# Two-layer hybrid trunk on one core: the order of the first loads, and the first normalisation

### Which function is being tuned?

```
m = silu(cond) @ w + b                       # w: 1024 x 6144; cond is c_ctx for prompt, c for sample
shift, scale, gate, ... = split(m, 6)
y = x * rsqrt(mean(x * x) + EPS) * norm_w
h = y * (1 + scale) + shift                  # modulate
z, xbc, dtr, q, k, v = split(h @ w_in)       # input projection of the even layer
dt = softplus(dtr + dt_bias)                 # 32 columns of w_in: the step sizes of the scan
```

### Which lines change?

Six edits. (1) SP issues the two halves of x first on its own queue, ahead of the `ada0` chunks. (2) ACT issues the identity first, then c and c_ctx (semaphore `c_in`), the one constant that the sum of squares needs (`mean_in`), and then the other eight row loads. The other constants and the two initial states of the scan are issued only after ACT's part of the first norm. (3) PE turns x first, then the 16 rows of c and c_ctx; the other rows are turned after the sums of squares. (4) POOL waits for `mods` before it issues its 26 loads, and the five that dt needs have a semaphore of their own, `dt_in`. (5) DVE multiplies x by the inverse root ahead of the modulation, in eight steps of 256 tokens. When the scale is there, DVE does scale and shift for the prompt (eight steps) and ACT for the sample (eight steps), each in one instruction. (6) The dt projection stands behind chunk 0 of `in0`; PE waits for the other small loads only after all the projections, and DVE's two copies of d_skip stand behind the convolution. The diff, cut to what matters:

```
@@ SP
+            sp.dma_start(xtok[:, 0, :], A["x_prompt"][0]).then_inc(S("x_in"), 16)
+            sp.dma_start(xtok[:, 1, :], A["x_sample"][0]).then_inc(S("x_in"), 16)
             for k in range(KT):
                 ada_load(0, k)
@@ POOL
             pool.memset(xpf, 0.0).then_inc(S("pad_zero"), 1)
-            load(wdt[:, :, :], w_in[0][:, 2560:2592].rearrange("(k p) n -> p k n", p=P))
...
+            pool.wait_ge(S("mods"), 1)
+            load(wdt[:, :, :], w_in[0][:, 2560:2592].rearrange("(k p) n -> p k n", p=P), "dt_in")
+            load(dtb[:, 0:16], spread(A["dt_bias_fwd"][0], 16), "dt_in")
+            load(dtb[:, 16:32], spread(A["dt_bias_bwd"][0], 16), "dt_in")
+            load(alog[:, 0:16], spread(A["a_log_fwd"][0], 16), "dt_in")
+            load(alog[:, 16:32], spread(A["a_log_bwd"][0], 16), "dt_in")
@@ PE
             pe.wait_ge(S("ident_in"), 16)
-            pe.wait_ge(S("rows_in"), 160)
-            turn(ps[:, 0, 0:P], rows[:, 0, :])
-            turn(ps[:, 0, P:P + 106], rows[0:106, 1, :], 106).then_inc(S("rows_turned"), 1)
             pe.wait_ge(S("x_in"), 32)
...
+            pe.wait_ge(S("c_in"), 32)
+            turn(ps[:, 6, 0:16], rows[0:16, 1, :], 16).then_inc(S("c_turned"), 1)
+
+            def turn_rows():
+                pe.wait_ge(S("rows_in"), 128)
+                turn(ps[:, 5, 0:P], rows[:, 0, :])
+                turn(ps[:, 5, P:P + 106], rows[0:106, 1, :], 106).then_inc(S("rows_turned"), 1)
@@ PE, project
+                        if n == ("in0", 0) and m == 0:
+                            wait_h(0, k)
@@ PE, projections
+                    if l == 0 and j == 0:
+                        dt_project()
@@ PE
-            def even():
-                pe.wait_ge(S("small_in"), SMALL)
+            def dt_project():
+                pe.wait_ge(S("dt_in"), DT_SMALL)
                 for s in range(NS):
                     for k in range(KT):
-                        wait_h(0, k)
                         last = mm(pe, ps[:, 0, T + 32 * s:T + 32 * s + 32], hT[:, k, tk(s)], wdt[:, k, :], k == 0, k == KT - 1)
                 last.then_inc(S("dt_raw"), 1)
+
+            def even():
                 projections(0)
+                pe.wait_ge(S("small_in"), SMALL)
+                pe.wait_ge(S("consts_in"), 32)
@@ PE
-            pe.wait_ge(S("consts_in"), 16)
+            pe.wait_ge(S("mean_in"), 16)
             norm(0)
+            turn_rows()
             pe.wait_ge(S("csilu"), 2)
@@ ACT
             load(cst[:, IDENT:IDENT + 1, :], A["consts"][:, IDENT:IDENT + 1, :], "ident_in")
-            load(cst[:, IDENT + 1:, :], A["consts"][:, IDENT + 1:, :], "consts_in")
-            load(xtok[:, 0, :], A["x_prompt"][0], "x_in")
-            load(xtok[:, 1, :], A["x_sample"][0], "x_in")
-            act.wait_ge(S("feat_ready"), 1)
+            load_row(CVEC, A["c"][0].rearrange("(r p) -> r p", p=P), "c_in")
+            load_row(CCTX, A["c_ctx"].rearrange("(r p) -> r p", p=P), "c_in")
+            load(cst[:, MEAN_D:MEAN_D + 1, :], A["consts"][:, MEAN_D:MEAN_D + 1, :], "mean_in")
+            load_row(BADA, A["b_ada"].rearrange("l (r p) -> (l r) p", p=P))
...
+            act.wait_ge(S("c_ready"), 1)
@@ ACT, norm
+                if i == 0:
+                    act.wait_ge(S("scale0"), 1)
+                    act.wait_ge(S("x_normed"), KT)
+                    for k in range(KT):
+                        act.activation(hT[:, k, tk(1)], hT[:, k, tk(1)], ACT.Identity, bias=mods[:, 0, k, 1:2], scale=mods[:, 0, 8 + k, 1:2]).then_inc(S("h_ready"), NS)
+                    load(cst[:, ONES:MEAN_D, :], A["consts"][:, ONES:MEAN_D, :], "consts_in")
+                    load(cst[:, MEAN_V:, :], A["consts"][:, MEAN_V:, :], "consts_in")
+                    for d, name in enumerate(("state_ssd_fwd", "state_ssd_bwd")):
+                        load(W(2)[:, d * D:(d + 1) * D].rearrange("p (i n) -> p i n", i=8),
+                             A[name][0, 0].rearrange("(i a) q n -> (a q) i n", a=2), "h0_in")
@@ DVE, ahead of norm
+            dve.wait_ge(S("c_turned"), 1)
+            dve.tensor_copy(feat[:, CVEC:CVEC + 16], ps[:, 6, 0:16]).then_inc(S("c_ready"), 1)
@@ DVE, norm
                 if i == 0:
+                    for k in range(KT):
+                        tt(hT[:, k, :], xT[:, k, :], rstd[:, 0, :], ALU.mult).then_inc(S("x_normed"), 1)
+                    dve.wait_ge(S("rows_turned"), 1)
+                    step(dve.tensor_copy(feat[:, 0:P], ps[:, 5, 0:P]))
+                    step(dve.tensor_copy(feat[:, CONVW:234], ps[:, 5, CONVW:234]))
+                    dve.memset(zero, 0.0).then_inc(S("set_up"), 1)
                     ada_copy(0)
                     ada_add(0)
+                    dve.wait_ge(S("scale0"), 1)
+                    dve.wait_ge(S("x_normed"), KT)
+                    for k in range(KT):
+                        ts(hT[:, k, tk(0)], hT[:, k, tk(0)], mods[:, 0, 8 + k, 0:1], mods[:, 0, k, 0:1], ALU.mult, ALU.add).then_inc(S("h_prompt"), 1)
+                    return
```

More of the change, by code:

```diff
@@ L376, in build, with load @@
         O_STEPS = 6
-        SMALL = 16 * (7 + 8 + 2 + 1 + 4)
+        DT_SMALL = 16 * 5
+        SMALL = 16 * (2 + 8 + 2 + 1 + 4)
         @block.gpsimd
         def _(pool):
-            def load(dst, src):
-                pool.dma_start(dst, src).then_inc(S("small_in"), 16)
+            def load(dst, src, name="small_in"):
+                pool.dma_start(dst, src).then_inc(S(name), 16)
             def spread(src, n):
@@ L416, in _ @@
             pool.wait_ge(S("conv_done"), CONV_TILES)
-            pool.wait_ge(S("consts_in"), 16)
+            pool.wait_ge(S("consts_in"), 32)
             for n in range(4):
@@ L471, in wait_h @@
                 pe.wait_ge(S("h_ready"), (i * KT + k + 1) * NS)
+                if i == 0:
+                    pe.wait_ge(S("h_prompt"), k + 1)
             def project(n, b, by_token):
@@ L929, in load @@
                 act.dma_start(dst, src).then_inc(S(name), 16)
[L931 to L941, removed]
@@ L942, in _, with load_row @@
-            load(cst[:, IDENT:IDENT + 1, :], A["consts"][:, IDENT:IDENT + 1, :], "ident_in")
-            load(cst[:, IDENT + 1:, :], A["consts"][:, IDENT + 1:, :], "consts_in")
-            load(xtok[:, 0, :], A["x_prompt"][0], "x_in")
-            load(xtok[:, 1, :], A["x_sample"][0], "x_in")
-            act.wait_ge(S("feat_ready"), 1)
+            load(cst[:, IDENT:IDENT + 1, :], A["consts"][:, IDENT:IDENT + 1, :], "ident_in")
+            def load_row(lo, src, name="rows_in"):
+                load(rows[lo % P:lo % P + src.shape[0], lo // P, :], src, name)
@@ new lines, in _ @@
+            load_row(CVEC, A["c"][0].rearrange("(r p) -> r p", p=P), "c_in")
+            load_row(CCTX, A["c_ctx"].rearrange("(r p) -> r p", p=P), "c_in")
+            load(cst[:, MEAN_D:MEAN_D + 1, :], A["consts"][:, MEAN_D:MEAN_D + 1, :], "mean_in")
+            load_row(BADA, A["b_ada"].rearrange("l (r p) -> (l r) p", p=P))
+            load_row(NMIX, A["norm_mix_w"].rearrange("l (r p) -> (l r) p", p=P))
+            load_row(NFFN, A["norm_ffn_w"].rearrange("l (r p) -> (l r) p", p=P))
+            load_row(CONVW, A["conv_w"][0].rearrange("t (r p) -> (t r) p", p=P))
@@ L947, in _ @@
+            load_row(CONVB, A["conv_b"][0].rearrange("(r p) -> r p", p=P))
+            load_row(SSDN, A["ssd_norm_w"][0].rearrange("(r p) -> r p", p=P))
+            load_row(GLAN, A["gla_norm_w"][0].rearrange("(r p) -> r p", p=P))
+            load_row(FINN, A["final_norm_w"].rearrange("(r p) -> r p", p=P))
+            act.wait_ge(S("c_ready"), 1)
             act.wait_ge(S("csp_zero"), 1)
@@ L949, in _ @@
             act.activation(csp[:, :, 1], feat[:, CVEC:CVEC + KT], ACT.Silu).then_inc(S("csilu"), 1)
-            for d, name in enumerate(("state_ssd_fwd", "state_ssd_bwd")):
-                load(W(2)[:, d * D:(d + 1) * D].rearrange("p (i n) -> p i n", i=8),
-                     A[name][0, 0].rearrange("(i a) q n -> (a q) i n", a=2), "h0_in")
             def norm(i):
@@ L962, in norm @@
                 act.activation(rstd[:, 0, :], ps[:, 0, 0:T], ACT.Sqrt, bias=eps[:, :]).then_inc(S("rms"), 1)
-                if i < 4:
+                if i == 0:
+                    act.wait_ge(S("scale0"), 1)
[7 more added lines that the diff above has]
+                             A[name][0, 0].rearrange("(i a) q n -> (a q) i n", a=2), "h0_in")
+                elif i < 4:
                     l, c = i // 2, 24 * (i % 2)
                     for k in range(KT):
-                        act.wait_ge(S("h_scaled"), i * KT + k + 1)
+                        act.wait_ge(S("h_scaled"), (i - 1) * KT + k + 1)
                         for s in range(NS):
@@ L1165, in _ @@
                 dve.memset(pref[:, i:i + 1], float(4 - i)).then_inc(S("set_up"), 1)
-            dve.wait_ge(S("rows_turned"), 1)
             dve.memset(lr[:, :], 1.0).then_inc(S("set_up"), 1)
-            dve.memset(zero, 0.0).then_inc(S("set_up"), 1)
```

(10 more changed lines are left out.)

9 lines of the change are left out of this document (1 added, 8 removed).

### What does the profiler show before the change?

The page is one execution under the profiler, slowest core; times in us unless marked ns, Lnnn a source line. Parts: engine busy times, 40 slices in busy tenths (PEclk is TensorE's granted clock), DMA queues, the critical chain, the costliest instruction groups (busy, mean ns, idle before and its releaser), DMA issues.

```text
span 1177.7 us, 12269 instructions
## 1 busy us (share of the span) xinstructions
PE 1024.6 (87%) x5342; PEld 649.7 (55%) x5342; DVE 273.2 (23%) x537; ACT 197.0 (17%) x396; POOL 33.6 (3%) x34
## 2 busy tenths in 40 slices
PE   0699998874399789999999699977898899999995
PEld 0388886453277564444444378755686545555533
DVE  0246003634500430000000310037145210000003
ACT  0120113333300321000000220122003200000002
POOL 5000101200000000000000000000000000000000
PEclk9879999988789889999999999987987899999998
DMA  9656665620046819999999736741726499999970
GB/s 307 223 189 205 216 213 191 214 72 1 0 162 244 334 57 408 424 425 425 424 425 425 247 108 206 249 188 36 285 72 250 166 410 424 425 424 425 425 335 36
DMA packets 75535, 303.06 MB, mean 257 GB/s; under 512 B 5261, under 2 KB 40855, under 8 KB 44631
## 3 DMA queue, kind: packets, MB, share of 16 engines
q1 hardware_dynamic: 67232, 294.67, 64.4%
q10 hardware_dynamic: 7479, 6.74, 1.8%
q0 software_dynamic: 768, 0.83, 0.4%
HBM read 298.81 MB, written 3.41 MB: 257 GB/s over the span
## 4 chain that ended last, share of the span: by engine, by line
PE 74%; issue 11%; DVE 7%; ACT 4%; DMA 3%; POOL 1%; ACTq 1%; POOLq 0%; DVEq 0%
PE ps L285 71%; PE ps L433 3%; DMA xtok<-in_x_sample_dram 2%; ACT wide L1039 1%; POOL xpad L422 1%; ACT xtok L1103 1%; DVE rstd L1202 1%; DMA ring<-in_w_ada_dram 1%; DVE tiny L1336 1%; ACTq L929 0%; DVE zs L1310 0%; POOLq L104 0%; ACT L962 0%; DVE wide L1356 0%; DVE xpad L1404 0%
## 5 line engine op out<-in xcount | busy, mean ns | idle before, releaser
L285 PE MATMUL ps<-ring,wide 128*64 128x512 f32 x768 | 168.1, 593 | 0.0
L285 PE MATMUL ps<-hT,ring 128*128 128x256 f32 x640 | 143.7, 385 | 0.0
L285 PEld LDWEIGHTS ps<-hT,ring 128*128 128x128 f32 x640 | 122.3, 193 | 25.4 <-ACT zs L1069 2.5
L285 PEld LDWEIGHTS ps<-ring,wide 128*64 128x64 f32 x768 | 54.8, 137 | 108.0 <-issue 107.7
L285 PE MATMUL ps<-wide 128*128 128x256 f32 (+3 forms) x512 | 81.9, 328 | 5.7 <-DVE wide L1292 2.3
L285 PEld LDWEIGHTS ps<-wide 128*128 128x128 f32 (+1 forms) x512 | 67.1, 175 | 27.2 <-issue 13.6
L285 PE MATMUL ps<-wide,xtok 128*128 128x128 f32 x512 | 63.3, 285 | 4.0 <-ACT xtok L1103 4.0
L1527 DVE TENSOR_TENSOR wide<-wide,ps 128x512 f32<-128x512 f32 x16 | 16.7, 1046 | 214.3 <-PE ps L285 214.3
L285 PEld LDWEIGHTS ps<-wide,xtok 128*128 128x128 f32 x512 | 61.8, 201 | 4.6 <-issue 4.6
L1188 DVE COPY ev<-ps 128x512 f32<-128x512 f32 x6 | 4.1, 690 | 254.4 <-PE ps L285 156.8
L285 PE MATMUL ps<-qT,wide 128*64 128x512 f32 x128 | 58.4, 598 | 1.4 <-ACT wide L1126 1.4
(11 more groups left out here) (251 smaller groups left out, 1041.1 us busy)
## 6 DMA issues: line engine op xcount, KB each, us to landing
ring<-in_w_gate_exp_dram SPq DMA_DIRECT2D x64, 1024.0 KB, 13.1
ring<-in_w_ada_dram SPq DMA_DIRECT2D x48, 1024.0 KB, 6.5
ring<-in_w_up_exp_dram SPq DMA_DIRECT2D x32, 1024.0 KB, 15.4
ring<-in_w_in_even_dram SPq DMA_DIRECT2D x16, 1024.0 KB, 5.6
zs<-in_w_up_exp_dram SPq DMA_DIRECT2D x16, 1024.0 KB, 15.8
yatt<-in_w_up_exp_dram SPq DMA_DIRECT2D x16, 1024.0 KB, 17.8
qT<-in_w_down_exp_dram SPq DMA_DIRECT2D x16, 1024.0 KB, 10.6
xpad<-in_w_down_exp_dram SPq DMA_DIRECT2D x16, 1024.0 KB, 12.6
```

The lines of the kernel that those rows point to most:

```text
L285: return pe.matmul(out, lhsT, rhs, start=first, stop=last, skip_group_check=shared)
```

### How long did it take before?

| | |
|---|---|
| median of three runs | 1175.55 us (1175.34 to 1179.53) |
| the profiled execution | 1179.51 us, span 1177.7 us |
| PE busy | 1024.6 us (87%) |
| PE weight loads busy | 649.7 us (55%) |
| DVE / ACT / POOL busy | 273.2 / 197.0 / 33.6 us |
| mean granted PE clock | 0.933 |
| DMA | 303.06 MB, 257 GB/s over the span |

### Faster or slower?

Run time went down by 2.4%.

The changed kernel takes 1147.93 us (median of four runs, 1147.33 to 1148.85); the kernel before took 1175.86 us beside it (1175.34 to 1179.53). The ratio is 0.9757, 95% interval 0.9737 to 0.9776: 27.9 us faster by the medians, where 26.8 was forecast. The profiled executions are further apart: 1179.51 and 1147.33 us, spans 1177.7 and 1145.5, 32.2 us.

The account below looks back on a forecast made before the run. PE carries 74% of the chain, delayed at the head by late x and identity loads. Head 24.9, norm 1.05 and dt 2.2, less wait 1.3, gave 26.8 us off 1175.55: 1149 us, range 1143 to 1159.

Parts of the forecast that it names:

- Landing of x: Start of kernel: x and identity, heading their queues, land at 6.3 instead of 32.5 us; gain 26.2 us (17.4 to 26.6).
- From x to the first product: First transpose to first modulation product: old 10.4 us plus 1.3, so it starts at 18.0 instead of 42.91; 24.9 gained.
- The modulation: First product to end of the last stays 10.9 us, relative to PE; tail to the scale stays 3.2 us.
- The clock: Chunk 0 of the projection: clock again 0.75 on the mean, so it keeps 9.56 us; bounds 6.8 and 13.6.
- The dt projection: Behind dense chunk 0 it runs at 2.4 GHz, bound by weight loads: 6.1 us instead of 8.3, gain 2.2.
- The new wait: Behind chunk 0, PE waits at dt_in for POOL's last dt load, landing at 43.5: cost 1.3 us (0 to 8.6).
- The sum: Whole kernel: 24.9 + 1.05 + 2.2 - 1.3 = 26.8 us gained, taken off the median 1175.55: 1148.8.
- A: Dt loads late: PE stalls behind chunk 0 by up to 8.6 us instead of 1.3; about 1156 us; chance 0.14.
- D: Five dt loads served one after the other: stall 34.7 instead of 1.3 us, 1182 us; chance 0.03.
- B: Head late: rows or identity land late, ada starts 3 to 9 us later; 1152 to 1158 us; chance 0.10.
- C: Clock doesn't drop: chunk 0 takes 6.8 us, last modulation chunk and turn 1.9 less; 1144 us; chance 0.10.
- E: x still shares the engines with six chunks, landing near 27 instead of 6.3; about 1170 us; chance 0.03.

Follow-up runs that it names:

- The run with the two extra buffers: Changed kernel with the seventh and eighth modulation chunk in two buffers free at the start, so SP issues all eight at once: 1145.76 us, ratio to before 0.9730.
- thin fill: Changed kernel with unread identity-times-x products on PE behind the sixth, seventh and eighth modulation chunk and the turn: 1150.54 us.
- the last experiment of the section on the head: Changed kernel with those unread PE products, and the dt projection one chunk later, behind chunk 1 of in0: 1144.24 us, ratio to before 0.9728.

### Why was the prediction right, and where its steps were off?

The time was forecast at 1149 and came at 1147.9. By its steps, in the times of the profiled execution:

| step | predicted | measured |
|---|---|---|
| PE's first transpose | 6.3 | 5.93 |
| first modulation product | 18.0 | 16.84 |
| first product to end of the eighth chunk | 10.9 | 11.7 |
| to the scale | 3.2 | 3.1 |
| scale to first projection matmul | 0.55 | 0.68 |
| chunk 0 | 9.56 | 8.97 |
| wait for the dt loads | 1.3 | 0.20 |
| dt projection | 6.1 | 3.6 |
| chunk 1 starts | 49.7 | 45.15 |

**Landing of x** was right: a load at the head of a queue lands like the earlier trace rows's first chunk. The upper bound, the identity's old 14.3 us, is what x got again on ACT's queue (14.1 and 14.9 us).

**From x to the first product** was 0.8 us too long. 0.3 of it is the turning of the rows, taken at its old 0.65, where PE was through in 0.35. The other 0.5 is most of the 0.65 that was added for the copy of c and two silu: from the first transpose to the sums of squares it took 5.25 us, before 5.09. The zero for late rows held, with nothing to spare.

**The modulation** was called relative to PE and unchanged. That failed by 0.8 us: PE is now so early that the stream binds. The prediction had the numbers for it (the sixth chunk at 21.4, PE wanting it at 22.5) and stopped there. Its cover of 1.1 us was also a slip: a chunk of 1024 KB is 1.05 MB in the unit of the 376 GB/s, so x and six chunks with the small loads are 7.64 MB and land at 22.3, 0.2 us ahead of PE. As it came, PE was 1.2 us earlier, the sixth was there at 21.64 and each further one 2.5 us behind it, whatever PE does. The run with the two extra buffers shows this.

**The clock.** A low clock in chunk 0 was expected and was there (0.79 on the mean, before 0.74). The fill shows what PE did in either case. In the changed kernel PE had been busy 2.13 of the 5 us ahead of the eighth chunk, and the grant fell to 0.50. With the thin fill it had been busy 4.21 of them, and the grant stayed at 1.00 through chunk 0. The Trainium skill's rule (TensorE: Matmul & The Clock Gate, Part 1) is that the low clock is the default and activity releases it; this pair of traces agrees.

**The dt projection** is the term that was mis-sized most: 6.1 us predicted, 3.6 measured. I took the mean duration of a weight load, 0.19 us, as the pace of a load and its matmul. In the changed kernel the mean duration of such a load is 192 ns again, yet 32 of them pass in 3.65 us, 0.114 each: the recorded durations overlap each other. The duration of an instruction in a pipeline isn't its spacing; the spacing is what a sum wants. The gain was 4.7 us, not 2.2.

**The new wait** was called at 1.3 and came at 0.20, though chunk 0 was done 0.8 us earlier than foreseen: the last dt load landed at 41.5, 7.02 us after its issue instead of 9.0. The Trainium skill (DMA: Bandwidth & Descriptors, "Anatomy of one DMA") gives some 2 us for 8 KB, by which, as an estimate, it would have landed by 37; the trace disagrees again. The experiments say that this wait matters more than its 0.20 us: once chunk 0 got faster it grew to 1.51 us, and the clock fell behind it.

**The sum** of 26.8 us has to be set against two numbers. Between the profiled executions it was 32.2: the sum is 5.4 too small, 2.5 of it from dt, 1.1 from the wait, 0.6 from chunk 0, 1.2 from the earlier first product less 0.8 from the chunks, 1.05 in the rest of the kernel, less 0.2 for chunk 1 of before, which was put at 76.50. Between the medians it was 27.9. The profiled execution of before was 3.7 us above its median, in the group with the lower clock, and the profiled one of after 0.6 below. The steps were read from that execution and their sum was taken off the median, and this made an underestimate look exact. The prediction was right in its mechanism and its bounds; that the number came within 1.1 us is partly luck.

**The rivals.** A (the dt loads late) and D (slower by them) fell: the last of the five took 7.02 us and landed 9.7 us after the first was issued, so they overlap. B (a late head) fell. C (the clock stays high) fell for the change itself; the last experiment of the section on the head made it come true, worth 3 to 4 us, near the 4.6 that the rival priced. E fell.

What stays open: how much of the 2.2 us of the run with extra buffers is the edit's; what the identity, the mean constant and the place of the dt projection are worth by themselves in the changed kernel; and where in the executions of before with the higher mean clock it is higher, since none of them has a profile.

### What carries over to other kernels?

At the start of a kernel give the first position in each queue to what the compute engine's first instruction needs, and check everything that this instruction waits for: moving x alone brought 8.2 of 27.9 us. Small loads that nobody needs yet slowed the large ones and the row loads here, so put them behind the stretch in which the stream of large loads is the bound. Place thin PE work behind dense work, and look at what the engine waits for next before buying it clock: the gain of a warmer chunk 0 was lost in the next wait until that was gone too.

### What did the runs show of the hardware?

- 160 KB in five small loads delayed the landing of the sixth 1 MB chunk by 3.0 us (that of the eighth, which was also issued later, by 4.3) and that of the row loads by 3.3 us; all 26 small loads, 0.83 MB, by 9.0 and 5.7 us. With all 26 the engines' busy share was 1.01 instead of 1.02 while the rate went from 412 to 285 GB/s.
- The same 32 weight loads and matmuls of 32 columns took 7.00 us at a granted clock of 0.50 and 3.65 at 1.00, that is about half.
- A wait of 1.51 us, between 7.17 us of dense work and thin work behind it, was followed by a fall of the granted clock to 0.50; a wait of 0.20 us at the same place was not.
- The duration of a 128x128 float32 weight load was recorded as 192 ns, while 32 such loads, each with its matmul, passed in 3.65 us, 0.114 us each.
